# Order of the wide and narrow products in the paired units of a mixer and gated feed-forward layer

## The chip, the cores and the metric

One core of one Trainium2 chip. The metric is device time in microseconds (us) for one execution of the program; shorter is better. The kernel before took 409.44 us, the median of three runs (409.28 to 409.79).

## What is computed

One layer on 256 tokens of 1024 channels, all in float32. A normalised input is projected into the columns of three mixers (attention, a state-space mixer and a matrix LSTM), their results are projected back and added to the input, and a gated feed-forward with a causal convolution over the gate follows:

```python
h = rmsnorm(x, norm1_w)
proj = h @ w_in                       # columns for the three mixers
mix = concat([attention(...), ssd(...), mlstm(...)])
x = x + mix @ w_out
h = rmsnorm(x, norm2_w)
gate, val = split(h @ ffn_w_up, 2)    # 2 * 2816 columns
gate = causal_dwconv(gate, conv_w, conv_b)
x = x + (gelu(gate) * val) @ ffn_w_down
```

The part that matters here is `h @ w`, for some column groups of `w_in` and for all of `ffn_w_up`.

## The kernel before

**Split numbers.** Every weight and every activation is held as a rounded high part and a remainder (`whi`, `wlo`; `hT[:, k, 0, :]`, `hT[:, k, 1, :]`), and a product is the sum of high by high, high by low and low by high. `hT` holds the activations turned, channels on partitions: for input channel group `k` (8 groups of 128) it has 256 high columns and, right behind them, 256 low columns.

**Units.** The weights come in units of 1 MB (128 lines by 2048 columns), which go round three slots (`NR`). SyncE loads a unit, ScalarE makes the high part (line 453), VectorE the remainder (line 925; GpSimd for eight of them, line 413), and TensorE uses the unit after `lo_ready`. A slot is loaded anew when its remainder is made, and its high part is made anew when TensorE has signalled `unit_done`.

**Paired units** (`pairs`, lines 1527 to 1540) hold two blocks `j` of 128 output channels for all eight `k`. The weights stand still and the activations stream. For each `k` and `j` there are two products: a wide one, with `whi` standing and all 512 columns of `hT[:, k]` streaming, and a narrow one, with `wlo` standing and the 256 high columns streaming. The narrow one adds to the left 256 columns of what the wide one wrote. Each of the two blocks has its own 512 columns of a 1024-column PSUM tensor, `home`; those 512 columns are called a bank here. ScalarE copies the right 256 columns out and VectorE adds the left ones (`low_copy`, `halves_sum` in the feed-forward).

The order in a unit is `k` outermost, then `j`, and wide before narrow, but narrow before wide in the last `k`, so that the wide one closes the sum. Both products of a block follow each other directly, and the kernel goes from one bank to the other after every second product. Each product has a weight load of its own.

**Where paired units run.** Thirty-four in all: units 2 to 9 (the columns that go through a convolution), units 20 to 23 (the gate `z`), and 22 in the feed-forward, two in each of 11 groups of 256 gate channels. Units 2 to 6 follow each other with nothing between. The first two feed-forward units are run in halves of four `k` (lines 1952 to 1959), and the first of them, and its second half, pass `turned=s.h2_lo`: before each `k` TensorE waits until VectorE has made the remainder of that channel group (line 1371). The other 20 run in ten steps (`step`, line 1961): one paired unit into `pj[0]`, one into `pj[1]`, then a unit of the down projection.

**The other units** use `products` (lines 1493 to 1498): three products of 512 columns, one after another, into one bank, then on to the next bank. A down unit (`rows_times_pair`) has 24 of these.

The order of TensorE's work is the order of the program; there is no planner. SyncE's loads, ScalarE's and VectorE's work have hand-written orders of their own and meet TensorE at semaphores.

Of the kernel before, what the change touches and what calls it, by code (L numbers as in the profile page):

```python
# [11 lines left out]
P = 128  # L12
# [23 lines left out]
def build(nc, A, out):  # L36
    _, T, D = A["x"].shape
    NT = T // P
    KD = D // P
# [26 lines left out]
    with ExitStack() as ctx:  # L66
        def sb(name, shape, dt=F32):
            return ctx.enter_context(nc.sbuf_tensor(name, shape, dt))
# [10 lines left out]
        whi = sb("whi", [P, NR, 2048], F32R)  # L79
        wlo = sb("wlo", [P, NR, 2048], F32R)  # L80
        hT = sb("hT", [P, KD, 2, T], F32R)
# [138 lines left out]
        def step_slot(c):  # L220
            return (U_FFN + 2 + c) % NR
# [1270 lines left out]
        def _(pe):  # L1492
# [33 lines left out]

            def pairs(home, slot, ks, turned=None):

                for k in ks:
                    if turned:  # L1530
                        pe.wait_ge(turned, k + 1)
                    for j in range(2):
                        w = slice(k * 256 + j * P, k * 256 + (j + 1) * P)
                        ps = home[:, j * 512:(j + 1) * 512]
                        if k < KD - 1:
                            nc.tensor.matmul(ps, whi[:, slot, w], hT[:, k, :, :], start=k == 0, stop=False, skip_group_check=True)  # L1536
                        ins = nc.tensor.matmul(ps[:, 0:T], wlo[:, slot, w], hT[:, k, 0, :], start=False, stop=False, skip_group_check=True)  # L1537
                        if k == KD - 1:
                            ins = nc.tensor.matmul(ps, whi[:, slot, w], hT[:, k, :, :], start=False, stop=True, skip_group_check=True)  # L1539
                return ins  # L1540

            def rows_times_pair(dst, a_hi, a_lo, slot, first, last, ready=None, z_read=False, ffn=False):
# [309 lines left out]
            for u in range(U_OUT):  # L1852
                g, half = divmod(u, 2)
                if u >= U_Z + NT:
                    pe.wait_ge(s.z_sum, u - U_Z - 1)
                elif u >= U_Z:
                    pe.wait_ge(*read_by[G_Z - NT + u - U_Z])
                    pe.wait_ge(s.p_masked, 2)
                elif u in freed:
                    pe.wait_ge(s.conv_done, freed[u])  # L1860
                elif half == 0 and g >= NCONV:
                    pe.wait_ge(*read_by[g - 2])
                if u >= 2:
                    lo_ready(pe, u)
                if u == 0:
                    first_unit(pj[0]).then_inc(s.unit_done, 1)
                elif u == 1:
                    channels_first(pj[0], u, half, s.lo_T, s.w1_lo).then_inc(s.unit_done, 1)
                elif u < 2 * NCONV:
                    pairs(conv_home(u), u % NR, range(KD)).then_inc(s.unit_done, 1)  # L1870
                elif u >= U_Z:
                    pairs(pj[u % 2], u % NR, range(KD)).then_inc(s.unit_done, 1)
                else:
                    tokens_first(pj[g % 2], u % NR, half).then_inc(s.unit_done, 1)
                for job, args in jobs.get(u, []):
                    job(*args)
# [74 lines left out]
            lo_ready(pe, U_FFN)  # L1951
            first, rest = range(KD // 2), range(KD // 2, KD)
            pairs(pj[0], U_FFN % NR, first, s.h2_lo)
            x2_turn(1)
            spread_r()
# [16 lines left out]
            b, slot = (FJ - 1) % 2, step_slot(0)  # L1972
# [94 lines left out]
```

## Time and profile before

| | |
|---|---|
| median of three runs | 409.44 us (409.28 to 409.79) |
| profiled execution, first to last instruction | 407.5 us |
| TensorE products, busy | 402.4 us, 2257 products |
| VectorE busy | 305.0 us |
| ScalarE busy | 263.2 us |
| GpSimd busy | 48.0 us |
| data read from HBM | 72.74 MB |

The page gives the profiled execution by its span alone; what lies around the span is not shown, and the span stands 1.9 us below the median of the runs. The profile models the end of a product, so that products overlap in it by up to 0.2 us: a product's price is read from the distance between the start of one and the start of the next, in the timeline, and not from its duration. PE is TensorE, DVE VectorE, ACT ScalarE, POOL GpSimd. In a row of the timeline the first number is the start in us from the start of the span, the second the time taken.

### The profile page before, as it was taken

Reading aid. Unit: us, or ns where it says so; the run is one execution under the profiler, and the core shown is the slowest. Engines: PE = TensorE matmul, PEld = TensorE weight load, DVE = VectorE, ACT = ScalarE, POOL = GpSimd, SP = SyncE. Lnnn points to the kernel's source line nnn. Section 1 sums busy time; section 2 is a strip of 40 time slices with the busy share of each in tenths; the row PEclk is TensorE's granted clock in tenths of the full one; section 3 lists DMA queues with packets and bytes.
Section 4 is the critical chain, followed back from the end, with each engine's and each line's share of the span. In section 5 each row is a group of like instructions: output and inputs, shape, how many; then the busy total and the mean of one; then the engine's idle time right before and its main releaser. Section 6 shows DMA issues by size and latency. Waiting matters only on the chain.

```text
span 407.5 us, 6020 instructions
## 1 busy us (share of the span) xinstructions
PE 402.4 (99%) x2257; PEld 345.9 (85%) x2257; DVE 305.0 (75%) x445; ACT 263.2 (65%) x363; POOL 48.0 (12%) x30
## 2 busy tenths in 40 slices
PE   8999999999999999999999999999999999999996
PEld 8988888788888888888888888888888888888885
DVE  4989869777666889879766778976777667776775
ACT  6979889884499865897536575555554565535540
POOL 3107975410011000000004000000000000000000
PEclk9999999999999999999999999999999999999999
DMA  8845764674453522236554256555445555355202
GB/s 308 340 166 191 276 258 158 250 229 178 139 236 117 195 103 105 103 125 237 194 180 195 105 190 224 206 185 216 166 155 210 202 206 193 128 208 198 97 2 103
DMA packets 12644, 74.09 MB, mean 182 GB/s; under 512 B 1336, under 2 KB 2768, under 8 KB 4432
## 3 DMA queue, kind: packets, MB, share of 16 engines
q1 hardware_dynamic: 12616, 73.81, 50.1%
q8 instruction: 14, 0.23, 0.2%
q14 instruction: 6, 0.05, 0.0%
q10 hardware_dynamic: 8, 0.00, 0.0%
HBM read 72.74 MB, written 1.07 MB: 181 GB/s over the span
## 4 chain that ended last, share of the span: by engine, by line
PE 98%; DMA 1%; DVE 0%; ACT 0%; issue 0%; ACTq 0%
PE pj L1536 25%; PE pj L1537 14%; PE pj L1496 8%; PE pj L1498 8%; PE pj L1497 8%; PE mx L1561 6%; PE mx L1497 6%; PE mx L1498 6%; PE mx L1496 6%; PE pj L1539 4%; PE mx L1558 2%; PE mx L1536 2%; PE mx L1537 1%; DMA x_pad<-in_x 1%; PE pj L1606 1%; PE pj L1614 0%
## 5 line engine op out<-in xcount | busy, mean ns | idle before, releaser
L925 DVE TENSOR_TENSOR wlo<-w_b,whi 128x2048 fp32r<-128x2048 f32 x55 | 125.9, 2290 | 46.0 <-ACT whi L453 46.0
L1536 PE MATMUL pj<-hT,whi 128*128 128x512 f32 x434 | 153.8, 396 | 0.0
L453 ACT CAST whi<-w_b 128x2048 fp32r<-128x2048 f32 x63 | 120.2, 1908 | 27.7 <-PE pj L1498 22.0
L1537 PE MATMUL pj<-hT,wlo 128*128 128x256 f32 x496 | 133.9, 280 | 0.0
L1536 PEld LDWEIGHTS pj<-hT,whi 128*128 128x128 f32 x434 | 81.4, 188 | 18.6 <-issue 0.5
L1537 PEld LDWEIGHTS pj<-hT,wlo 128*128 128x128 f32 x496 | 93.6, 189 | 2.4
L413 POOL TENSOR_TENSOR wlo<-w_b,whi 128x2048 fp32r<-128x2048 f32 x8 | 37.1, 4642 | 117.2 <-ACT whi L453 97.1
L841 ACT COPY st_b<-pj 128x512 f32<-128x512 f32 x22 | 12.9, 587 | 41.2 <-PE pj L1539 41.2
L1496 PE MATMUL pj<-whi,hT 128*128 128x512 f32 x96 | 38.2, 398 | 0.0
L1498 PE MATMUL pj<-whi,hT 128*128 128x512 f32 x96 | 37.5, 390 | 0.0
L1497 PE MATMUL pj<-wlo,hT 128*128 128x512 f32 x96 | 37.4, 389 | 0.0
L1498 PE MATMUL mx<-whi,mixT_lo 128*128 128x512 f32 x86 | 33.6, 390 | 0.0
L1497 PE MATMUL mx<-wlo,mixT_hi 128*128 128x512 f32 x86 | 33.6, 390 | 0.0
L1496 PE MATMUL mx<-whi,mixT_hi 128*128 128x512 f32 x86 | 33.4, 389 | 0.0
L870 ACT ACTIVATE cb_b<-acc 128x512 f32<-128x512 f32 x10 | 6.3, 632 | 28.0 <-DVE acc L1419 28.0
L1403 DVE TENSOR_TENSOR mqkT<-st_b,pj 128x512 f32<-128x512 f32 x22 | 15.0, 683 | 11.8 <-ACT st_b L841 11.8
L1539 PE MATMUL pj<-hT,whi 128*128 128x512 f32 x62 | 23.1, 395 | 0.0
L1498 PEld LDWEIGHTS pj<-whi,hT 128*128 128x128 f32 x96 | 18.0, 188 | 3.9
L1496 PEld LDWEIGHTS pj<-whi,hT 128*128 128x128 f32 x96 | 18.0, 188 | 3.8 <-issue 0.3
L1497 PEld LDWEIGHTS pj<-wlo,hT 128*128 128x128 f32 x96 | 18.1, 188 | 3.5
L1012 DVE SCALAR_TENSOR_TENSOR acc<-pj,par,acc 128x255 f32<-128x255 f32 (+2 forms) x42 | 18.2, 475 | 3.3 <-ACT acc L499 2.8
L1419 DVE SCALAR_TENSOR_TENSOR acc<-gr,par,acc 128x255 f32<-128x255 f32 (+1 forms) x40 | 17.5, 479 | 2.4 <-ACT acc L846 1.2
(288 smaller groups left out, 611.2 us busy)
## 6 DMA issues: line engine op xcount, KB each, us to landing
w_b<-in_w_in SPq DMA_DIRECT2D x23, 1024.0 KB, 4.9
w_b<-in_w_up SPq DMA_DIRECT2D x22, 1024.0 KB, 4.8
w_b<-in_w_down SPq DMA_DIRECT2D x11, 1024.0 KB, 4.8
w_b<-in_w_out SPq DMA_DIRECT2D x8, 1024.0 KB, 4.8
seg_b<-ld_rows SPq DMA_DIRECT2D x4, 512.0 KB, 6.5
x_pad<-in_x SPq DMA_DIRECT2D x2, 512.0 KB, 3.8
w_b<-in_w0c SPq DMA_DIRECT2D x1, 512.0 KB, 6.0
Wm_b<-m_rows_d SPq DMA_DIRECT2D x1, 512.0 KB, 5.6
```

The costliest lines, as they stand in the source:

```text
L413: nc.gpsimd.tensor_tensor(wlo[:, u % NR, :], wraw[:, u % NR, :], whi[:, u % NR, :].bitcast(F32), ALU.subtract).then_inc(s.lo_pool, 1)
L453: nc.scalar.copy(whi[:, slot, :], wraw[:, slot, :]).then_inc(s.hi_done, 1)
L925: nc.vector.tensor_tensor(wlo[:, slot, :], wraw[:, slot, :], whi[:, slot, :].bitcast(F32), ALU.subtract).then_inc(s.lo_done, 1)
L1012: ins = nc.vector.scalar_tensor_tensor(out=acc[:, b, i, back:T], in0=conv_block(g, b, i)[:, 0:T - back], scalar=par[:, w:w + 1], in1=acc[: ...
L1419: ins = nc.vector.scalar_tensor_tensor(out=acc[:, 0, k, back:T], in0=gr[:, k, 0:T - back], scalar=par[:, bass.ds(i * 2 + (p_fcw + FC * (2 ...
L1496: pe_mm(ps, a_hi, b_hi, start=start, stop=False, skip_group_check=shared)
L1497: pe_mm(ps, a_hi, b_lo, start=False, stop=False, skip_group_check=shared)
L1498: return pe_mm(ps, a_lo, b_hi, start=False, stop=stop, skip_group_check=shared)
L1536: nc.tensor.matmul(ps, whi[:, slot, w], hT[:, k, :, :], start=k == 0, stop=False, skip_group_check=True)
L1537: ins = nc.tensor.matmul(ps[:, 0:T], wlo[:, slot, w], hT[:, k, 0, :], start=False, stop=False, skip_group_check=True)
L1539: ins = nc.tensor.matmul(ps, whi[:, slot, w], hT[:, k, :, :], start=False, stop=True, skip_group_check=True)
L1561: return nc.tensor.matmul(dst, a, b, start=start, stop=stop)
```

## The change

Only `pairs` changes. The two blocks' products are taken in turns: in a first pass through the `k`, block 0's wide product and block 1's narrow one; in a second pass, block 1's wide and block 0's narrow. Within one call wide and narrow alternate from the first product to the last, and each product goes to the other bank than the one before it, except where the first pass meets the second. The narrow product of block 1 is now the first to write its bank. The waits of `turned` stand in the first pass. The number of products, of weight loads and of columns stays, and no other function changes.

```diff
             def pairs(home, slot, ks, turned=None):
 
-                for k in ks:
-                    if turned:
-                        pe.wait_ge(turned, k + 1)
-                    for j in range(2):
-                        w = slice(k * 256 + j * P, k * 256 + (j + 1) * P)
-                        ps = home[:, j * 512:(j + 1) * 512]
-                        if k < KD - 1:
-                            nc.tensor.matmul(ps, whi[:, slot, w], hT[:, k, :, :], start=k == 0, stop=False, skip_group_check=True)
-                        ins = nc.tensor.matmul(ps[:, 0:T], wlo[:, slot, w], hT[:, k, 0, :], start=False, stop=False, skip_group_check=True)
-                        if k == KD - 1:
-                            ins = nc.tensor.matmul(ps, whi[:, slot, w], hT[:, k, :, :], start=False, stop=True, skip_group_check=True)
+                for j in range(2):
+                    for k in ks:
+                        if turned and j == 0:
+                            pe.wait_ge(turned, k + 1)
+                        wide, narrow = (slice(k * 256 + i * P, k * 256 + (i + 1) * P) for i in (j, 1 - j))
+                        nc.tensor.matmul(home[:, j * 512:(j + 1) * 512], whi[:, slot, wide], hT[:, k, :, :],
+                                         start=k == 0 and j == 0, stop=k == KD - 1 and j == 1, skip_group_check=True)
+                        ins = nc.tensor.matmul(home[:, (1 - j) * 512:(1 - j) * 512 + T], wlo[:, slot, narrow], hT[:, k, 0, :],
+                                               start=k == 0 and j == 0, stop=k == KD - 1 and j == 1, skip_group_check=True)
                 return ins
```

## Rows read from the trace of the kernel before

**Rows 1.** The page: busy time, granted clock in 40 slices, chain by engine.

```profile
PE 402.4 (99%) x2257; PEld 345.9 (85%) x2257; DVE 305.0 (75%) x445; ACT 263.2 (65%) x363; POOL 48.0 (12%) x30
...
PEclk9999999999999999999999999999999999999999
...
PE 98%; DMA 1%; DVE 0%; ACT 0%; issue 0%; ACTq 0%
```

**Rows 2.** Groups of TensorE by line and shape: the wide products of paired units.

```profile
L1536 PE MATMUL pj<-hT,whi 128*128 128x512 f32 x434 | 153.8, 396 | 0.0
...
L1539 PE MATMUL pj<-hT,whi 128*128 128x512 f32 x62 | 23.1, 395 | 0.0
L1536 PE MATMUL mx<-hT,whi 128*128 128x512 f32 x42 | 14.9, 398 | 0.0
...
L1539 PE MATMUL mx<-hT,whi 128*128 128x512 f32 x6 | 2.2, 398 | 0.0
```

**Rows 3.** Timeline of TensorE, a step's unit into pj[0]: start, time taken, line.

```profile
298.47 0.39 PE L1536 MATMUL pj<-hT,whi 128*128 128x512 f32 x1
...
298.81 0.40 PE L1536 MATMUL pj<-hT,whi 128*128 128x512 f32 x1
...
299.16 0.40 PE L1536 MATMUL pj<-hT,whi 128*128 128x512 f32 x1
299.40 0.28 PE L1537 MATMUL pj<-hT,wlo 128*128 128x256 f32 x1
299.52 0.40 PE L1536 MATMUL pj<-hT,whi 128*128 128x512 f32 x1
...
299.87 0.40 PE L1536 MATMUL pj<-hT,whi 128*128 128x512 f32 x1
...
303.05 0.40 PE L1536 MATMUL pj<-hT,whi 128*128 128x512 f32 x1
```

**Rows 4.** The same timeline: the unit's last products, the unit into pj[1], the down unit.

```profile
303.52 0.40 PE L1539 MATMUL pj<-hT,whi 128*128 128x512 f32 x1
303.76 0.28 PE L1537 MATMUL pj<-hT,wlo 128*128 128x256 f32 x1
...
304.11 0.39 PE L1536 MATMUL pj<-hT,whi 128*128 128x512 f32 x1
...
304.81 0.39 PE L1536 MATMUL pj<-hT,whi 128*128 128x512 f32 x1
...
308.62 0.39 PE L1536 MATMUL pj<-hT,whi 128*128 128x512 f32 x1
...
309.67 0.39 PE L1496 MATMUL mx<-whi,mixT_hi 128*128 128x512 f32 x1
```

**Rows 5.** Timeline of TensorE: first product of unit 2, first behind unit 6.

```profile
22.86 0.40 PE L1536 MATMUL pj<-hT,whi 128*128 128x512 f32 x1
...
50.92 0.49 PE L1558 MATMUL mx<-ident,xdt_b 128*128 128x128 f32 x3
```

**Rows 6.** Timeline of TensorE: two half units of the feed-forward's start; the second begins at 226.26.

```profile
224.53 0.40 PE L1536 MATMUL pj<-hT,whi 128*128 128x512 f32 x1
...
226.26 0.39 PE L1536 MATMUL pj<-hT,whi 128*128 128x512 f32 x1
...
226.61 0.40 PE L1536 MATMUL pj<-hT,whi 128*128 128x512 f32 x1
```

**Rows 7.** Timeline of TensorE: three products of 512 columns in a down unit.

```profile
297.56 0.39 PE L1498 MATMUL mx<-whi,mixT_lo 128*128 128x512 f32 x1
297.79 0.39 PE L1496 MATMUL mx<-whi,mixT_hi 128*128 128x512 f32 x1
298.02 0.39 PE L1497 MATMUL mx<-wlo,mixT_hi 128*128 128x512 f32 x1
```

**Rows 8.** Timeline of VectorE and TensorE: remainders of groups 0 to 3; first unit's start.

```profile
218.35 1.66 DVE L1371 SCALAR_TENSOR_TENSOR hT<-mx,par,hT 128x256 fp32r<-128x256 f32 x4 [0.30 <-ACT hT L826]
...
219.35 0.39 PE L1536 MATMUL pj<-hT,whi 128*128 128x512 f32 x1
```

## The prediction

> **What bounds the kernel now.** I read the page first: TensorE is busy for 402.4 of 407.5 us, the chain that ended last is 98% TensorE, and the granted clock is full (9 in every slice, the 2.4 GHz level) [rows 1]. No other engine ends a wait that counts, so a nanosecond more or less between two products goes into the time one for one, and what is to be found is how far apart products start. The sum is made against the profiled span of 407.5 us; the median of the runs, 409.44, stands 1.9 above it, and I add that back at the end.
>
> Then the groups by line, for the counts: 434 + 62 + 42 + 6 = 544 wide products in paired units [rows 2], with as many narrow ones by the code, so 34 units of 16 pairs. Then the timeline of one feed-forward step, for the starts. In the unit into pj[0] the starts of wide products lie 0.35, 0.36 and 0.35 us apart and repeat: 298.81 to 299.87 is 1.06 us for three pairs, and 298.81 to 303.05 is 4.24 us for twelve, 0.3533 a pair [rows 3]. In the unit into pj[1], 304.81 to 308.62 is 3.81 us for eleven, 0.3464 a pair [rows 4]. The same products thus run in two rhythms, which I call slow and quick. The units say it too: 298.47 to 304.11 is 5.64 us, 304.11 to 309.67 is 5.56 [rows 3, 4]. The step repeats like this, so one stands for all ten.
>
> A rhythm holds as long as wide and narrow alternate: no unit changes its own between its first pairs and its last k. It holds through a call's end too: of the two half units at the start of the feed-forward, the second begins at 226.26 behind a narrow product, and 224.53 to 226.61, six pairs across that border, is 2.08 us, 0.3467 a pair [rows 6]. What turns slow to quick is, as I read it, the swap in the last k: by the code two narrow products lie between the wide ones at 303.05 and 303.52, and behind the narrow one at 303.76 comes the unit's last wide one and then, at 304.11, the next unit's first, with no narrow one between; behind that the quick rhythm begins [rows 3, 4].
>
> **Part by part.**
>
> *Counts.* The change adds and removes no product, load, wait or signal; VectorE, ScalarE, GpSimd and the queues of SyncE keep their work and order. A unit signals behind its last narrow product instead of its last wide one: the narrow one starts some 0.12 us before the unit's border and lasts 0.28, the wide one starts 0.23 before and lasts 0.40, so both end about 0.16 us behind it. Zero for whoever waits, and those have a whole unit's cover: over 5 us.
>
> *The change of bank.* In before, a narrow product follows the wide one in the same bank: 299.16 to 299.40 is 0.24 us [rows 3]. After, it goes to the other bank. That occurs in before in the last k alone: 303.52 to 303.76, again 0.24 [rows 4]. Products of 512 columns cost 0.23 with a change of bank (297.56 to 297.79) and without (297.79 to 298.02) [rows 7]. I take zero. The bounds: if the bank is what makes the slow rhythm, all 544 pairs go at the quick one. Units 2 to 6 would take 80 x 0.3467 = 27.73 against 28.06 us now (22.86 to 50.92) [rows 5], -0.33; ten steps 0.1 less each, -1.0; and four other slow units among the convolutions and z, with a half unit at the feed-forward's start, about -0.5: in all -1.8 us. The other end: every pair costs the longest interval shown, 0.36 (299.16 to 299.52) [rows 3], against 0.350, the middle of the two rhythms: 544 x 0.010 = +5.4 us.
>
> *Two narrow and two wide in a row go.* This is the part I price. Inside a call nothing but alternation is left, and at most borders a narrow product stands before the next wide one. In a step the unit into pj[0] begins as before, behind the wide products of a down unit, so it falls into the slow rhythm as before: 16 pairs at 0.3533 with a short first interval, 5.64 us, no change. But nothing turns the rhythm at its end, and the unit into pj[1] runs slow: 16 x 0.3533 = 5.65 instead of 5.56, +0.093. Nine steps: +0.85 us. Units 2 to 6 follow each other directly, begin slow, and change their rhythm at borders now: 80 x 0.3533 = 28.27 against 28.06, +0.21 [rows 5]. At the feed-forward's start the pairs run quick across a border [rows 6]; there the rhythm now lasts into step 0, whose first unit is slow today: -0.12. The seven units that come behind transposes or small products (7 to 9, 20 to 23) take their rhythm from how they start, which I can't tell: zero, with bounds of 0.1 each way for each, some 0.25 together if they fall independently. Sum: 0.85 + 0.21 - 0.12 = **+0.94 us**, 408.4 us of span, 410.4 in the metric.
>
> *The waits of `turned`.* The first pass takes a new k every 0.35 us instead of 0.70. VectorE makes the four remainders from 218.35 in 1.66 us, so they are there at 218.77, 219.18, 219.60 and 220.01, an even division; TensorE starts at 219.35 and will want them at 219.35, 219.70, 220.05 and 220.40 [rows 8]. Cover is left for each, 0.39 us for the last; without it VectorE's 0.42 would show in place of 0.35, 0.2 us for three. The second half's four are made before the half between is over. Zero.
>
> Here the Trainium skill speaks (TensorE: Matmul & The Clock Gate, Back-to-back issue gap): the gap goes by the columns that stream, and in a real stream by load and product together. By its isolated figures a pair is some 216 + 109 = 325 ns, an estimate from that page, whatever the order, and the change would be worth zero. The rows show 346 and 353 for the same pair, so the trace disagrees with a single price.
>
> **The rivals.**
>
> *No change: a border resets the rhythm.* The wait for the next unit's remainder, the signal or the return to the first k could do what the swap does now. Then pj[0] stays slow and pj[1] quick, less some 0.01 a unit for the swap that is gone; with the gain of step 0 it is -0.1 to -0.4 us, 409.0 to 409.3. For it: every change to quick that I saw lies at a border. Against it: the rhythm that crosses a border at 226.26 [rows 6]; that one has waits, but no signal. A fixed price whatever the order gives the same time.
>
> *Faster: the bank sets the slow rhythm.* In before each narrow product adds to columns that the wide one just before it was writing; after, the products alternate banks. If a write and the next add to the same columns cost the slow rhythm's excess, 353 - 346 = 7 ns a pair, it is gone everywhere: -1.8 us, 407.6. It decides where a bank's turn comes, in each pair. For it: in every slow unit the narrow products follow their own bank's wide ones. Against it: in the quick units they do too [rows 4], and products of 512 columns pay nothing for either [rows 7].
>
> *Slower by more: the turn of banks costs.* If each product into the other bank waits a few ns, the intervals become those of the slow rhythm's longest: at 3 ns a pair on top of the forecast +1.6, 412.0; up to +5.4, 414.8, at the bound. Against it: rows 7 again.
>
> **How the numbers follow.** The forecast (slow throughout the steps) has 0.52: of all borders seen, the one without two wide products kept its rhythm. A reset, or one price, 0.22. Bank gain 0.16. Bank cost 0.10. The forecast's own range is 410.0 to 410.9 (the seven units' 0.25, and units 2 to 6). With the reset and the same 0.25 about it, 408.8 to 409.6, and a part of the outer cases, 408.7 to 411.2 leaves out some 2 in 10. A measurement tells about 0.2%, 0.82 us, from no change; +0.94 is just over it, so of the forecast's 0.52 I put 0.32 above and 0.20 within. Faster 0.16; within 0.20 + 0.22 = 0.42; slower 0.32 + 0.10 = 0.42.
>
> **What would show it.** In the timeline of the changed kernel: units into pj[0] at 5.64 us and units into pj[1] at 5.65, the starts of wide products repeating at 1.06 us for three pairs in both; the five units 2 to 6 together near 28.3; waits before no k of the first feed-forward unit. If pj[1] stays at 5.55, the rhythm is set anew at borders. If both show 0.3467, banks or a start in another phase have made it quick. An interval of 0.12 between narrow and wide that grows would speak for a price of the bank. Steps that differ among themselves, with the same products in the same order, would make the whole reading wrong.

## The result and the profile after

The changed kernel is slower, by about what was forecast: the ratio to before is 1.0032, with a 95% interval of 1.0022 to 1.0042 (seven runs each). On 409.6 us that is +1.3 us, 0.9 to 1.7; the medians, 410.62 us and 409.67, lie 0.95 apart. The profiled span went from 407.5 to 408.6, +1.1.

The page answers to [rows 1]: the same number of products, the same clock, the same chain. Nothing on it shows a cause: of the engines' busy times only PE's moves by more than 0.3 us, by 0.8.

```profile
PE 403.2 (99%) x2257; PEld 345.7 (85%) x2257; DVE 304.8 (75%) x445; ACT 263.1 (64%) x363; POOL 48.2 (12%) x30
...
PEclk9999999999999999999999999999999999999999
...
PE 98%; DMA 1%; DVE 0%; ACT 0%; issue 0%; ACTq 0%
```

The starts show it. This is the timeline of TensorE in the changed kernel, in the step that answers to [rows 3, 4]: line 1534 is the wide product, 1536 the narrow one, 1496 to 1498 the down unit.

```profile
298.82 0.39 PE L1534 MATMUL pj<-hT,whi 128*128 128x512 f32 x1
...
303.40 0.40 PE L1534 MATMUL pj<-hT,whi 128*128 128x512 f32 x1
...
304.35 0.28 PE L1536 MATMUL pj<-hT,wlo 128*128 128x256 f32 x1
304.46 0.40 PE L1534 MATMUL pj<-hT,whi 128*128 128x512 f32 x1
...
305.52 0.40 PE L1534 MATMUL pj<-hT,whi 128*128 128x512 f32 x1
...
310.11 0.40 PE L1496 MATMUL mx<-whi,mixT_hi 128*128 128x512 f32 x1
...
311.06 0.39 PE L1497 MATMUL mx<-wlo,mixT_hi 128*128 128x512 f32 x1
...
315.62 0.39 PE L1534 MATMUL pj<-hT,whi 128*128 128x512 f32 x1
```

The unit into pj[0] runs from 298.82 to 304.46, 5.64 us as before. The border is at 304.46, behind the narrow product at 304.35, and the slow rhythm goes straight through it: 303.40, 304.46 and 305.52 are three pairs and 1.06 us apart. So the unit into pj[1] takes 5.65 us (to 310.11) where it took 5.56. The down unit, which the change does not touch, takes 5.51 us (to 315.62): its first four products take 0.95 us (310.11 to 311.06), 0.24 each, and only later do they settle to 0.23. It took 5.46 us in before, from 309.67 [rows 4] to the next step's first product:

```profile
315.13 0.39 PE L1536 MATMUL pj<-hT,whi 128*128 128x512 f32 x1
```

A step is 16.80 us by the changed kernel's rows; over eight steps it is 16.79 against 16.66 before.

Two other stretches of the changed kernel's timeline: units 2 to 6, from the first product of unit 2 to the first behind unit 6 (answers to [rows 5]), and the last 24 pairs ahead of step 0's down unit, from 234.66.

```profile
22.84 0.40 PE L1534 MATMUL pj<-hT,whi 128*128 128x512 f32 x1
...
51.11 0.27 PE L1556 MATMUL mx<-ident,xdt_b 128*128 128x128 f32 x1
...
234.66 0.39 PE L1534 MATMUL pj<-hT,whi 128*128 128x512 f32 x1
...
242.98 0.39 PE L1496 MATMUL mx<-whi,mixT_hi 128*128 128x512 f32 x1
```

The first is 28.27 us against 28.06, the slow rhythm throughout. The second is 8.32 us for 24 pairs, 0.3467 each: the quick rhythm of the start [rows 6] now lasts through all of step 0.

### The profile page after: what moved, and what is told of

It reads as the page before. It is cut to its first block, busy times and chain, and to the rows that moved or that the text cites. A ratio compares the mean times of both kernels' runs of the same rounds, so it can differ in the third digit from the quotient of the medians.

```text
span 408.6 us, 6020 instructions
## 1 busy us (share of the span) xinstructions
PE 403.2 (99%) x2257; PEld 345.7 (85%) x2257; DVE 304.8 (75%) x445; ACT 263.1 (64%) x363; POOL 48.2 (12%) x30
## 4 chain that ended last, share of the span: by engine, by line
PE 98%; DMA 1%; DVE 0%; ACT 0%; issue 0%; ACTq 0%
PE pj L1534 28%; PE pj L1536 14%; PE pj L1496 8%; PE pj L1498 8%; PE pj L1497 8%; PE mx L1559 6%; PE mx L1496 6%; PE mx L1498 6%; PE mx L1497 6%; PE mx L1534 3%; PE mx L1556 2%; PE mx L1536 1%; DMA x_pad<-in_x 1%; PE pj L1604 1%; PE pj L1612 0%; PE pj L1608 0%
## 5 line engine op out<-in xcount | busy, mean ns | idle before, releaser
L1536 PE MATMUL pj<-hT,wlo 128*128 128x256 f32 x496 | 139.0, 280 | 0.0
L1534 PEld LDWEIGHTS pj<-hT,whi 128*128 128x128 f32 x496 | 93.2, 188 | 22.8 <-issue 0.5
L1498 PEld LDWEIGHTS mx<-whi,mixT_lo 128*128 128x128 f32 x86 | 16.1, 188 | 3.7
```

Source lines behind the costliest of these rows:

```text
L1498: return pe_mm(ps, a_lo, b_hi, start=False, stop=stop, skip_group_check=shared)
L1534: nc.tensor.matmul(home[:, j * 512:(j + 1) * 512], whi[:, slot, wide], hT[:, k, :, :], start=k == 0 and j == 0, stop=k == KD - 1 and j == ...
L1536: ins = nc.tensor.matmul(home[:, (1 - j) * 512:(1 - j) * 512 + T], wlo[:, slot, narrow], hT[:, k, 0, :], start=k == 0 and j == 0, stop=k = ...
```

## The experiments

The theory after the result: the rhythm depends on the succession of wide and narrow products alone. Alternation keeps whatever rhythm there is, through borders too; two narrow and two wide products in a row can turn it. The rival: the bank that each product goes to has a price. The change altered both at once, so the first two kernels alter one each. Pairs are counted from 1 in the order of issue; "swap" means that a pair is issued narrow first. The diffs are shortened, with "..." where lines are left out.

**Alternation with the banks of before** (`e1_same_bank_no_swap`). `pairs` is written with a list of the pairs and a set of those to be swapped (counted from 0 there); `w` issues the wide product of block `jw`, `nr` the narrow one of block `jn`. Here every call hands over an empty `swap`.

```diff
-            def pairs(home, slot, ks, turned=None):
...
+            def pairs(home, slot, ks, turned=None, swap=()):
...
+                    order = [(k, j, j) for k in ks for j in range(2)]
+                for n, (k, jw, jn) in enumerate(order):
...
+                    wide, narrow = (slice(k * 256 + i * P, k * 256 + (i + 1) * P) for i in (jw, jn))
...
+                    if n in swap:
+                        nr()
+                        ins = w()
+                    else:
+                        w()
+                        ins = nr()
```

> Before's order (k outermost, the narrow product behind the wide one in the same bank), but wide ahead of narrow in the last k too, so that wide and narrow alternate throughout while banks are taken as before. Theory (the rhythm follows the succession of wide and narrow products alone): as the changed kernel, span 408.6 us, both units of a step slow at 5.64 and 5.65 us, down unit 5.50, some 1.1 us above before. Rival (the bank that each product goes to sets the price): as before, span 407.5, the unit into pj[1] at 5.56.

Measured: ratio to before 1.0035 (1.0021 to 1.0049), the changed kernel's loss. The timeline of a step, TensorE's first product of pj[0], pj[1], the down unit and the next step:

```profile
299.47 0.39 PE L1540 MATMUL pj<-hT,whi 128*128 128x512 f32 x1
...
305.11 0.40 PE L1540 MATMUL pj<-hT,whi 128*128 128x512 f32 x1
...
310.76 0.40 PE L1496 MATMUL mx<-whi,mixT_hi 128*128 128x512 f32 x1
...
316.26 0.39 PE L1540 MATMUL pj<-hT,whi 128*128 128x512 f32 x1
```

5.64, 5.65 and 5.50: the changed kernel's step, with before's banks. The swap that is gone is the whole loss in the steps; it needs no turn of banks. The profiled span, 409.3, is 0.7 above the expected 408.6, and none of that lies in the steps: unit 2 starts at 23.07 instead of the changed kernel's 22.84, unit 8 takes 5.88 us instead of 5.64, with a wait for VectorE behind it as in the third kernel below, and unit 9 takes 5.73 instead of 5.64.

**Turns of banks with the swap of before** (`e2_turns_with_swap`). Against the kernel above; the convolutions' and z's units are called with `swap=(14, 15)` as well.

```diff
-                if False:
+                if True:
                     order = [(k, j, 1 - j) for j in range(2) for k in ks]
...
-            pairs(pj[0], U_FFN % NR, rest, s.h2_lo, swap=()).then_inc(s.unit_done, 1)
-            pairs(pj[1], (U_FFN + 1) % NR, rest, swap=()).then_inc(s.unit_done, 1)
+            pairs(pj[0], U_FFN % NR, rest, s.h2_lo, swap=(6, 7)).then_inc(s.unit_done, 1)
+            pairs(pj[1], (U_FFN + 1) % NR, rest, swap=(6, 7)).then_inc(s.unit_done, 1)
...
-                    pairs(pj[h], step_slot(h), range(KD), swap=()).then_inc(s.unit_done, 1)
+                    pairs(pj[h], step_slot(h), range(KD), swap=(14, 15)).then_inc(s.unit_done, 1)
```

> The changed order with its turns of banks, but with the last two pairs of a unit issued narrow first, so that the succession of wide and narrow products is that of before. Theory (succession alone): as before, span 407.5 us, 5.64 for the unit into pj[0], 5.56 for pj[1], down unit 5.46. Rival (turns of banks cost): span stays near 408.6 with both units at 5.64 to 5.65.

Measured: ratio 1.0005 (0.9996 to 1.0014), no difference from before. Its step, with pj[0]'s first product, the down unit's first and the next step's:

```profile
298.70 0.39 PE L1540 MATMUL pj<-hT,whi 128*128 128x512 f32 x1
...
309.90 0.39 PE L1496 MATMUL mx<-whi,mixT_hi 128*128 128x512 f32 x1
...
315.36 0.39 PE L1540 MATMUL pj<-hT,whi 128*128 128x512 f32 x1
```

11.20 us for both paired units and 5.46 for the down unit, before's 5.64 + 5.56 and 5.46. With the succession of before, turns of banks cost nothing and gain nothing in the steps. The two kernels together exclude the bank as a cause there, in either direction, to the 0.01 us a step that the timeline shows.

**A swap early instead of late** (`e3_swap_early`). Against the first kernel, with before's banks: the second k narrow first, in unit 2 and in each step's unit into pj[0].

```diff
-                    pairs(conv_home(u), u % NR, range(KD), swap=()).then_inc(s.unit_done, 1)
+                    pairs(conv_home(u), u % NR, range(KD), swap=(2, 3) if u == 2 else ()).then_inc(s.unit_done, 1)
...
-                    pairs(pj[h], step_slot(h), range(KD), swap=()).then_inc(s.unit_done, 1)
+                    pairs(pj[h], step_slot(h), range(KD), swap=(2, 3) if h == 0 else ()).then_inc(s.unit_done, 1)
```

> Before's order of k and banks; no swap in the last k anywhere; instead the second k (pairs 3 and 4) is issued narrow first, in unit 2 and in each step's unit into pj[0] alone. Theory (a swap turns slow to quick wherever it stands, and the quick rhythm lasts through borders): pj[0] some 5.56 us, pj[1] 5.55, down unit 5.47, a step 16.58 instead of 16.66 before and 16.79 after; units 2 to 6 27.8 us; span near 406.5, that is 1.0 us below before. Rival (the quick rhythm needs two wide products at a border): both units slow, span near 408.6.

Measured: ratio 0.9993 (0.9984 to 1.0002), and a span of 407.6, not 406.5. The steps came out as expected; the front did not. First the timeline of a step, as above:

```profile
298.98 0.39 PE L1540 MATMUL pj<-hT,whi 128*128 128x512 f32 x1
...
304.55 0.39 PE L1540 MATMUL pj<-hT,whi 128*128 128x512 f32 x1
...
310.09 0.39 PE L1496 MATMUL mx<-whi,mixT_hi 128*128 128x512 f32 x1
...
315.57 0.39 PE L1540 MATMUL pj<-hT,whi 128*128 128x512 f32 x1
```

5.57, 5.54 and 5.48, 16.59 in all: both units quick, without two wide products at the border. Then the border behind unit 8 in the same kernel, TensorE's timeline and below it VectorE's, and the same two in before:

```profile
63.33 0.28 PE L1544 MATMUL pj<-hT,wlo 128*128 128x256 f32 x1
64.11 1.09 PE L1571 MATMUL mx<-ident,xbcT 128*128 128x128 f32 x8 [0.51 <-DVE xdt_b L1035]
...
63.38 0.68 DVE L1035 TENSOR_TENSOR xdt_b<-mx,cols 128x512 f32<-128x512 f32 x1
```

```profile
63.41 0.33 PE L1558 MATMUL mx<-ident,xbcT 128*128 128x128 f32 x1
...
62.68 0.68 DVE L1035 TENSOR_TENSOR xdt_b<-mx,cols 128x512 f32<-128x512 f32 x1
```

TensorE's last product of unit 8 starts at 63.33 and the next at 64.11, 0.78 us later: it waits for VectorE's copy, which ends at 64.06. In before that copy ends at 63.36 and TensorE's next product starts at 63.41, 0.31 us behind its last wide one (63.10) where 0.23 is usual, so TensorE waits there by a hair already. VectorE in turn follows ScalarE's exponentials and copies (the copy ahead of it starts at 60.38 in this kernel and at 59.68 in before). The wait is not the price of the quick units: VectorE's instruction that starts at 22.62 in before starts at 23.31 here, ahead of the first swapped product (23.79), so VectorE was 0.69 us late before any swap, and why is open; TensorE is not early either (unit 8 begins at 57.81, in before at 57.69). Up to that point TensorE's rhythm does not set the time alone: what quick units win ahead of a later VectorE is lost.

The swap in unit 2 missed, too: units 2 to 4 ran slow (5.65 us each) and only units 5 and 6 quick. And that turn, at the border at 40.03, has no swap near it and no wait that the profile shows: where the slow pattern's longest interval, 241 ns, was due, 232 ns came. At the other borders of units 2 to 6 without a swap the slow rhythm went on, in this kernel and in all the others. So alternation keeps the slow rhythm nearly always, not always; what turned it here is open.

**Where a swap turns the rhythm** (`e4_swap_phase`). The first kernel with a swap at pairs 5 and 6 of pj[0] in even steps and 7 and 8 in odd ones.

```diff
-                    pairs(pj[h], step_slot(h), range(KD), swap=()).then_inc(s.unit_done, 1)
+                    pairs(pj[h], step_slot(h), range(KD), swap=() if h else ((4, 5), (6, 7))[b]).then_inc(s.unit_done, 1)
```

> As the kernel without any swap (same banks as before), but with a swap in each step's unit into pj[0]: pairs 5 and 6 in the even steps, pairs 7 and 8 in the odd ones, no swap elsewhere. Theory in its simple form (any swap turns slow to quick): unit into pj[0] some 5.58 us in even steps and 5.59 in odd ones, pj[1] 5.55 in all. Rival (the swap turns it at one place of the three-pair pattern alone, the one that before has, 14 pairs in): slow goes on behind the swap at one place or both, pj[0] 5.64 and pj[1] 5.65.

Measured in one execution: an odd step (from 248.70), then an even one (from 265.44) to the start of the next, with the products about each swap. Two products of the same line in a row stand as one row (x2).

```profile
248.70 0.39 PE L1540 MATMUL pj<-hT,whi 128*128 128x512 f32 x1
...
250.45 0.40 PE L1540 MATMUL pj<-hT,whi 128*128 128x512 f32 x1
250.69 0.40 PE L1544 MATMUL pj<-hT,wlo 128*128 128x256 f32 x2
...
259.99 0.40 PE L1496 MATMUL mx<-whi,mixT_hi 128*128 128x512 f32 x1
...
265.44 0.39 PE L1540 MATMUL pj<-hT,whi 128*128 128x512 f32 x1
...
276.57 0.39 PE L1496 MATMUL mx<-whi,mixT_hi 128*128 128x512 f32 x1
...
282.05 0.39 PE L1540 MATMUL pj<-hT,whi 128*128 128x512 f32 x1
```

Odd: 11.29 us for both paired units, then 5.45 for the down unit; the slow rhythm goes on behind the swap. Even: 11.13 and 5.48; quick. So the simple form of the theory falls: a swap does not turn the rhythm everywhere. The expected rival falls as well, since the even place (four pairs in) is not before's place in the pattern of three pairs (14 pairs in), and yet it turns. What the failing places have in common is what stands before them: in the pattern of three pairs it is 233, 241 and 236 ns from a wide product to its narrow one, and the swap that failed followed the longest of them (250.45 to 250.69); so did the failed one in unit 2 of the kernel before this. This place rule was read off after the result; the next kernel puts it to the test.

**One swap of one pair** (`e8_one_swap`): pair 15 in the even steps, pair 16 in the odd ones.

```diff
-                    pairs(pj[h], step_slot(h), range(KD), swap=()).then_inc(s.unit_done, 1)
+                    pairs(pj[h], step_slot(h), range(KD), swap=() if h else ((14,), (15,))[b]).then_inc(s.unit_done, 1)
```

> No swap but one: a single pair issued narrow first in each step's unit into pj[0], pair 15 in the even steps, pair 16 in the odd ones (there the two wide products stand across the border). Theory (any two narrow and two wide ones in a row, begun outside the longest interval of the slow pattern, turn it): pj[1] quick at 5.55 in at least the steps where the swap does not follow the 241 ns interval. Rival (it takes the two pairs of before): pj[1] slow at 5.65 in all steps.

Measured in one execution: an odd step from 281.90 (the border lies in the row with two wide products), and an even step's unit into pj[1] from 304.30.

```profile
281.90 0.39 PE L1540 MATMUL pj<-hT,whi 128*128 128x512 f32 x1
...
287.31 0.63 PE L1540 MATMUL pj<-hT,whi 128*128 128x512 f32 x2
...
293.19 0.40 PE L1496 MATMUL mx<-whi,mixT_hi 128*128 128x512 f32 x1
...
304.30 0.40 PE L1540 MATMUL pj<-hT,whi 128*128 128x512 f32 x1
...
309.85 0.39 PE L1496 MATMUL mx<-whi,mixT_hi 128*128 128x512 f32 x1
```

Even: pj[1] from 304.30 to 309.85, 5.55, quick, by a single pair. Odd: both paired units together 11.29 us (281.90 to 293.19), slow, and there the swap follows the longest interval again. All steps of a parity are alike. The place rule held where it was put to the test.

**Does the weight load behind a narrow product set the pair?** (`e6_narrow_272_240` and `e7_narrow_288_224`). No swap, banks as before; the narrow products of the steps have another width, so that part of the remainder's product is left out (240, 224) or some of the product of both remainders is added (272, 288). The second kernel has `(288, 224)[b]`.

```diff
+                    both = hT[:, k, :, :].rearrange("p a t -> p (a t)")
...
+                        ins = nc.tensor.matmul(ps[:, 0:narrow], wlo[:, slot, w], both[:, 0:narrow], start=False, stop=k == KD - 1, skip_group_check=True)
...
-                    pairs(pj[h], step_slot(h), range(KD)).then_inc(s.unit_done, 1)
+                    pairs(pj[h], step_slot(h), range(KD), narrow=(272, 240)[b]).then_inc(s.unit_done, 1)
```

> No swap, banks as before, all steps' narrow products 272 columns wide in the even steps (16 columns of the remainder's product with the remainder are added for 16 tokens) and 240 in the odd ones (the remainder's product is left out for 16 tokens). 16 columns are 6.7 ns at 2.4 GHz. Theory A (the rhythm is a matter of how the streamed columns follow each other): a pair is 0.353 or 0.360 us with 272 columns and 0.340 or 0.347 with 240. Theory B (the weight load behind a narrow product sets the pair): 272 columns cost nothing beyond 0.353, and 240 columns save nothing, 0.353 or more.

> The same with 288 columns in the even steps (32 columns of the remainders' product added) and 224 in the odd ones (32 tokens left out of the remainder's product). Theory A: a pair is 0.360 (quick) or 0.367 (slow) with 288, 0.333 or 0.340 with 224. Theory B: 288 columns 0.360 at most, 224 columns no less than 0.353.

Measured in one execution each, the timeline of units into pj[1], first product of the unit and of the down unit behind it. With 240 columns, then 272:

```profile
288.90 0.39 PE L1536 MATMUL pj<-hT,whi 128*128 128x512 f32 x1
...
294.34 0.39 PE L1496 MATMUL mx<-whi,mixT_hi 128*128 128x512 f32 x1
...
305.56 0.40 PE L1536 MATMUL pj<-hT,whi 128*128 128x512 f32 x1
...
311.32 0.40 PE L1496 MATMUL mx<-whi,mixT_hi 128*128 128x512 f32 x1
```

With 224 columns, then 288:

```profile
288.40 0.27 PE L1537 MATMUL pj<-hT,wlo 128*128 128x224 f32 x1
288.50 0.40 PE L1536 MATMUL pj<-hT,whi 128*128 128x512 f32 x1
...
294.00 0.40 PE L1496 MATMUL mx<-whi,mixT_hi 128*128 128x512 f32 x1
...
305.27 0.39 PE L1536 MATMUL pj<-hT,whi 128*128 128x512 f32 x1
...
311.08 0.39 PE L1496 MATMUL mx<-whi,mixT_hi 128*128 128x512 f32 x1
```

A unit divided by its 16 pairs. What 16 columns should cost is taken from the start-to-start distances of uniform products, 227 ns for 512 columns (the down unit) and 120 for 256 (the narrow products just ahead of unit 2): 107 ns for 256 columns, 6.7 for 16.

| narrow columns | unit, us | a pair, ns | quick pair (346.7) plus 6.7 ns for 16 columns | excess, ns |
|---|---|---|---|---|
| 224 | 5.50 | 344 | 333 | 10 |
| 240 | 5.44 | 340 | 340 | 0 |
| 256 | 5.55 or 5.65 | 347 or 353 | 347 | 0 or 7 |
| 272 | 5.76 | 360 | 353 | 7 |
| 288 | 5.81 | 363 | 360 | 3 |

Neither theory holds over the row. By B, 240 columns should have saved nothing, and they saved all that the stream gives; by A, 224 and 288 should have lain on the line or 7 ns above it, and lie 10 and 3 above. With 224 columns the wide product starts 0.10 us behind the narrow one (288.40 to 288.50), so a load behind a narrow product need not hold the next one back longer than that, and the load alone does not explain 353 ns at 256, where the same distance is 0.11 to 0.12. What remains, argued and not shown, is that the excess depends on how the two lengths fit together; a fixed price per load or per column does not give this row. What in TensorE makes it so stays open.

**A version against before** (`e5_swap_in_steps`): before, with the late swap left out in the feed-forward alone and the early one put into each step's unit into pj[0]. The convolutions' and z's units keep before's order and banks.

```diff
-                    pairs(pj[h], step_slot(h), range(KD)).then_inc(s.unit_done, 1)
+                    pairs(pj[h], step_slot(h), range(KD), swap=() if h else (2, 3)).then_inc(s.unit_done, 1)
```

> Before, with the convolution's and z's units as they were; only the feed-forward's paired units change: no swap in the last k, and in each step's unit into pj[0] the second k (pairs 3 and 4) narrow first. Theory (a swap at that place turns slow to quick, quick lasts through borders, and the first units' end is set by VectorE and not by the rhythm): each step 16.59 us (5.565 + 5.546 + 5.48) against 16.66, ten times, and the first pairs quick too: span 406.8, 0.7 us below before, time some 0.2% below. Rival (what quick units win is taken back by a wait in the steps): span as before, 407.5, and a step of 16.66.

Measured: ratio 0.9988 (0.9977 to 0.9998), medians 409.45 and 409.62 us. The steps are those of the kernel with the early swap, 16.59 us each. The span, 407.9, was 1.1 above the expectation: in this execution unit 2 began at 23.65 instead of 22.86, behind the first products' wait for ScalarE (0.6 us), and unit 8 with its wait took 5.95 us against 5.72. That is the front again; the feed-forward gives what was expected. Its first product and the kernel's last one, and the last one in before:

```profile
220.47 0.39 PE L1540 MATMUL pj<-hT,whi 128*128 128x512 f32 x1
...
404.25 0.28 PE L1498 MATMUL pj<-whi,mixT_lo 128*128 128x256 f32 x1
```

```profile
403.82 0.28 PE L1498 MATMUL pj<-whi,mixT_lo 128*128 128x256 f32 x1
```

183.78 us against 184.47 in before (from 219.35 [rows 8]), -0.69, and the same 183.78 in the kernel with the early swap. That is 0.17% of the whole; the ratio gives 0.12%, with 0.02% to 0.23% as its interval, which only just excludes no gain. It has the lowest ratio here, but its interval overlaps that of the kernel with the early swap.

The front of this execution shows one thing more. Units 5 and 6, from the first product of unit 5 to the first behind unit 6, here, and the first of these rows in before:

```profile
40.50 0.39 PE L1540 MATMUL pj<-hT,whi 128*128 128x512 f32 x1
...
51.80 0.27 PE L1571 MATMUL mx<-ident,xdt_b 128*128 128x128 f32 x1
```

```profile
39.72 0.39 PE L1536 MATMUL pj<-hT,whi 128*128 128x512 f32 x1
```

The two take 11.30 us here, both slow, and 11.20 in before (to 50.92 [rows 5]), one slow and one quick, with the same products in the same order and banks; in the kernel with turns of banks and before's succession they take 11.11 (39.65 to 50.76), both quick. So in the front the succession does not fix the rhythm: where a unit's pattern begins can differ by a few ns from one execution to another, and with it where its last swap falls. Here the swap behind unit 5 followed a 240 ns interval and failed, and in before a 232 ns one and turned, as the place rule has it; what shifts the pattern is open.

## Why the prediction was right, and where it was short

The forecast was slower by 0.94 us, with its mechanism, and the range and the likeliest case held. By its steps, in us, from the two timelines:

| term | predicted | measured |
|---|---|---|
| pj[1] slow in nine steps | +0.85 | 9 x (11.29 - 11.20) = +0.83 |
| units 2 to 6 slow | +0.21 | 28.27 - 28.06 = +0.21 |
| first step quick | -0.12 | 23.56 - 23.68 = -0.12 (219.42 to 242.98 against 219.35 to 243.03) |
| seven units behind other work | 0, 0.25 either way | 168.31 - 168.43 = -0.12 (unit 6's end to the feed-forward's start) |
| down units of these steps | nothing | 9 x 0.041 = +0.37 |
| start to unit 2 | nothing | -0.02 |
| last product's start | +0.94 | 404.98 - 403.82 = +1.16 |

*The counts, the signals and the waits of `turned`* were rightly set at zero: the first feed-forward half unit takes 2.81 us in both. *The change of bank* was rightly set at zero, by the few borders of before that showed it, and is now shown by two kernels. *The border keeps the rhythm* was the least certain step: one border in before spoke for it. The changed kernel bears it out at every border inside units 2 to 6 and inside the steps; as a rule for every kernel it is too strong, for the kernel with the early swap turned once without cause that shows. The reset, the bank gain and the bank cost fall.

What was mis-sized is in the sentence that priced "two narrow and two wide in a row go": it priced paired units alone and let the down unit stand as before. Behind a slow unit that ends on a narrow product, the down unit's first products pay 0.04 us until they settle: 5.51 against 5.46. The timelines of the other kernels give 5.47 to 5.48 behind a quick unit that ends narrow, and 5.45 to 5.51 behind slow ones, by where the pattern of three pairs is cut off. These down units are more than all of the difference between 0.94 and 1.16; the seven units' -0.12 hides the rest: -0.13 from the border behind unit 8 and the transposes there, -0.09 from unit 9, which is quick now, and +0.10 from unit 23, which is slower (5.82 us against 5.73).

The rule of the Trainium skill that was weighed (TensorE: Matmul & The Clock Gate, Back-to-back issue gap: a gap by the columns that stream, with no term for the order) would have made the time the same. This case does not agree: the two kernels that differ in the order alone, the one without a swap and before, lie 0.35% apart.

One step was right by luck: the front. I took a nanosecond between products for a nanosecond of the whole everywhere. Behind unit 8 that is not so: TensorE meets VectorE's copy there with no slack in before, and in the kernel with the early swap, where VectorE came 0.70 us later, 0.78 us passed between two products. So "no other engine ends a wait that counts" was wrong for the front. A gain in units 2 to 6 ends there, and so does a part of a loss: the changed kernel is 0.19 us behind at 51.11 and 0.11 at 63.52, where it no longer waits.

## What to carry to other kernels

Where an engine is busy without a gap and only starts of neighbouring instructions can differ, read the distance from start to start by place, not the mean of a group: two rhythms 2% apart for the same instructions hid in one row of a table. An order that looks like a detail at the end of a loop (here a swap in the last k) can be what sets the pace of the next one, so take it out alone before moving anything else. And the stage in which an engine that is 100% busy meets another with no slack is one where its gains end.

## What was not expected of the hardware

Fewer streamed columns can be slower: a pair with 224 narrow columns took 344 ns, with 240 columns 340. A stream of alternating products of two lengths has several stable rhythms, 346.7 or 353.3 ns a pair with 512 and 256 columns, and can keep the one it has over 80 pairs (units 2 to 6 of the changed kernel); which it falls into depends on its entry. The slow one was turned by one pair in reversed order, except where that followed the longest interval of its pattern, and once, in unit 5 of the kernel with the early swap, by nothing that shows. One execution repeats its intervals to a nanosecond or two in all steps; from one execution to another the same units 5 and 6 took 11.20 or 11.30 us.
